# Ten weight slots instead of nine, and a loop body of five experts instead of three

## The edit

The ring of slots gets a tenth slot, `area(16, 16)`, where the cross attention's probabilities and values lay. Its first load (unit 9) stands between those of unit 4 and unit 5, and waits for the last product with the values (`s_pv` at the count that `cross_stage` notes in `cross_heads`). The small tiles of the experts' stage that lay in `area(16)` to `area(31)` move to other places. Ten slots and six units repeat after five items, so the first loop has five items in its body and five rounds (items 1 to 25), and the tail starts at item 26. The loops of ACT and DVE keep their form.

```diff
-MSLOTS = 9
-TRIPLES = 6
+MSLOTS = 10
+ROUND = 5
+ROUNDS = 5
...
+        cross_heads = []
...
                 att_count[key] += HEADS
+            cross_heads.append(att_count["pv"])
...
-        gu_s = [area(16 + b, 1) for b in range(2)]
-        hid = area(18, 2).rearrange("p (k n) -> p k n", n=CAP)
-        xg = area(20, 2).rearrange("p (k n) -> p k n", n=CAP)
-        ys = area(22, 2)
-        selt = area(24, 1)
+        gu_s = [area(42 + b, 1) for b in range(2)]
+        hid = area(59, 2).rearrange("p (k n) -> p k n", n=CAP)
+        xg = area(44, 2).rearrange("p (k n) -> p k n", n=CAP)
+        ys = area(61, 2)
+        selt = area(63, 1)
         rows_s = area(57, 2)
-        sel = area(25, 1)[:, 0:NT * CAP].rearrange("p (t n) -> p t n", t=NT)
-        selw = area(26, 1).rearrange("p (t n) -> p t n", t=NT)
-        g_s, u_s, sg, gs = (area(27 + k, 1).rearrange("p (b n) -> p b n", b=2) for k in range(4))
-        gt = area(31, 1)
+        sel = area(46, 1)[:, 0:NT * CAP].rearrange("p (t n) -> p t n", t=NT)
+        selw = ssq[:, :].rearrange("p (t n) -> p t n", t=NT)
+        g_s, u_s, sg, gs = (a.rearrange("p (b n) -> p b n", b=2) for a in (flat[:, 2048:2048 + S], flat[:, 2048 + S:2048 + 2 * S], root[:, :], rstd[:, :]))
+        gt = area(36, 1)
...
-        slots = [area(0, 16), at_hid, spare[:, :], ring01, ring23, at_whi, at_wlo, at_ht, at_hm]
+        slots = [area(0, 16), at_hid, spare[:, :], ring01, ring23, at_whi, at_wlo, at_ht, at_hm, area(16, 16)]
...
-        TAIL = 3 * TRIPLES + 1
+        TAIL = ROUND * ROUNDS + 1
...
-        def in_triple(t, j, l):
+        def in_round(t, j, l):
             n = PER * j + l
-            return t * (3 * PER // MSLOTS * 16) + (16 * (n // MSLOTS + 1) + AHEAD.get(n % MSLOTS, 0))
+            return t * (ROUND * PER // MSLOTS * 16) + (16 * (n // MSLOTS + 1) + AHEAD.get(n % MSLOTS, 0))
...
             load(sp, 4)
+            sp.wait_ge(s_pv, cross_heads[0])
+            load(sp, 9)
             sp.wait_ge(pre_done, N_PRE)
             load(sp, 5)
...
-            with sp.Fori(0, TRIPLES) as t:
-                for j in range(3):
+            with sp.Fori(0, ROUNDS) as t:
+                for j in range(ROUND):
                     for l in range(PER):
                         n = PER * (2 + j) + l
-                        sp.wait_ge(moe_used, t * (3 * PER) + (PER + n - MSLOTS + 1))
-                        load_unit(sp, bass.ds(t * 3 + (2 + j), 1), l, n % MSLOTS)
+                        sp.wait_ge(moe_used, t * (ROUND * PER) + (PER + n - MSLOTS + 1))
+                        load_unit(sp, bass.ds(t * ROUND + (2 + j), 1), l, n % MSLOTS)
...
-            with pe.Fori(0, TRIPLES) as t:
-                for j in range(1, 4):
-                    item(t * 3 + j, lambda l, j=j: (place(j, l), in_triple(t, j, l)))
+            with pe.Fori(0, ROUNDS) as t:
+                for j in range(1, ROUND + 1):
+                    item(t * ROUND + j, lambda l, j=j: (place(j, l), in_round(t, j, l)))
```

## What the kernel has to compute

```python
top_v, top_i = lax.top_k(logits, TOP_K)          # TOP_K = 4 of N_EXPERTS = 32
top_w = jax.nn.softmax(top_v, axis=-1)
...
gu = xb @ w_gate_up[e] + b_gate_up[e]
gate = jnp.minimum(gu[:, :D_EXPERT], SWIGLU_LIMIT)
up = jnp.clip(gu[:, D_EXPERT:], -SWIGLU_LIMIT, SWIGLU_LIMIT)
glu = gate * jax.nn.sigmoid(SWIGLU_ALPHA * gate)
return ((up + 1.0) * glu) @ w_down[e] + b_down[e]
```

## Baseline

| What | Value |
|---|---|
| three runs | 2478.58, 2484.46, 2484.59 us, median 2484.46 us |
| the profiled execution's own time | 2483.02 us |
| its span, first to last instruction | 2481.2 us |
| PE busy | 2425.2 us, 98% of the span |
| DMA share, mean over the span | 69.7% of 16 engines |
| DMA in the slices from 248 to 1116 us | over 0.9 of 16 engines, about 431 GB/s |
| granted TensorE clock | 0.999 |

### One profiled run, no edit

One profiled execution on the slowest core, in us unless ns is written; L12 is line 12 of the kernel. 1 busy time (PEld: TensorE's weight loads), 2 busy tenths in 40 slices (PEclk: granted clock), 3 DMA queues, 4 the chain that ended last, 5 costly groups with the idle time before them and its releaser, 6 DMA issues.

```text
span 2481.2 us, 49721 instructions
## 1 busy us (share of the span) xinstructions
PE 2425.2 (98%) x19512; PEld 1978.1 (80%) x19512; DVE 1434.4 (58%) x2911; ACT 1048.1 (42%) x1850; POOL 0.2 (0%) x4
## 2 busy tenths in 40 slices
PE   8999999999999999999999999999999999999998
PEld 7997555555555555558999988999999999999998
DVE  6763333333332323328876687667777676688766
ACT  5452222222222222216754466445454554467544
POOL 0000000000000000000000000000000000000000
PEclk9999999999999999999999999999999999999999
DMA  7476999999999999996355542555655355544553
GB/s 277 157 283 279 428 431 431 431 431 431 432 432 431 431 431 432 431 431 250 132 196 193 187 156 88 187 187 187 218 183 170 130 199 197 190 165 162 203 188 102
DMA packets 71332, 676.19 MB, mean 273 GB/s; under 512 B 8480, under 2 KB 8736, under 8 KB 15648
## 3 DMA queue, kind: packets, MB, share of 16 engines
q1 hardware_dynamic: 71200, 674.33, 69.7%
HBM read 662.76 MB, written 1.05 MB: 268 GB/s over the span
## 4 chain that ended last, share of the span: by engine, by line
PE 79%; DMA 14%; ACT 3%; DVE 3%; issue 1%; SPq 0%; DVEq 0%; ACTq 0%
DMA moe_w<-wdn 12%; PE bank L2968 11%; PE bank_pair L2986 7%; PE bank_pair L323 7%; PE bank_pair L324 7%; PE bank_pair L325 7%; PE bank_pair L2104 6%; PE bank_pair L2105 6%; PE bank_pair L2106 6%; PE bank L323 4%; PE bank L325 4%; PE bank L324 4%; PE bank L2951 1%; PE bank_pair L2975 1%; DMA ring<-post 1%
## 5 line engine op out<-in xcount | busy, mean ns | idle before, releaser
L288 ACT ACTIVATE w_hi<-ring 128x1024 fp32r<-128x1024 f32 (+1 forms) x486 | 496.1, 1051 | 442.3 <-PE bank_pair L2106 204.6
L295 DVE TENSOR_TENSOR w_lo<-ring,w_hi 128x1024 fp32r<-128x1024 f32 (+1 forms) x488 | 581.8, 1217 | 159.2 <-ACT w_hi L288 158.7
L2104 PE MATMUL bank_pair<-ht,w_hi 128*128 128x256 f32 x1349 | 373.9, 278 | 0.2 <-DVE big L2179 0.2
L2105 PE MATMUL bank_pair<-ht,w_lo 128*128 128x256 f32 x1344 | 372.8, 277 | 0.0
L2106 PE MATMUL bank_pair<-ht,w_hi 128*128 128x256 f32 x1344 | 372.5, 277 | 0.0
L2968 PE MATMUL bank<-moe_w,big 128*64 128x256 f32 x2432 | 274.7, 381 | 0.0
L3183 DVE TENSOR_SCALAR big<-bank_pair,big 128x64 f32<-128x64 f32 x256 | 60.9, 280 | 339.0 <-PE bank_pair L2975 339.0
L2106 PEld LDWEIGHTS bank_pair<-ht,w_hi 128*128 128x128 f32 x1344 | 253.6, 189 | 0.0
L2104 PEld LDWEIGHTS bank_pair<-ht,w_hi 128*128 128x128 f32 x1349 | 253.0, 188 | 0.8 <-issue 0.3
L2105 PEld LDWEIGHTS bank_pair<-ht,w_lo 128*128 128x128 f32 x1344 | 252.3, 188 | 0.1
L2968 PEld LDWEIGHTS bank<-moe_w,big 128*64 128x64 f32 x2432 | 170.1, 137 | 92.2 <-issue 7.3
(11 more groups left out here) (429 smaller groups left out, 4620.9 us busy)
## 6 DMA issues: line engine op xcount, KB each, us to landing
ring<-post SPq DMA_DIRECT2D x213, 1024.0 KB, 4.8
moe_w<-wgu SPq DMA_DIRECT2D x76, 2048.0 KB, 24.3
moe_w<-wdn SPq DMA_DIRECT2D x38, 2048.0 KB, 24.6
big<-wgu SPq DMA_DIRECT2D x26, 2048.0 KB, 25.2
ring<-wgu SPq DMA_DIRECT2D x19, 2048.0 KB, 21.1
spare<-wdn SPq DMA_DIRECT2D x19, 2048.0 KB, 24.4
ring<-pre SPq DMA_DIRECT2D x27, 1024.0 KB, 4.8
spare<-wgu SPq DMA_DIRECT2D x7, 2048.0 KB, 22.3
```

The costliest lines, as they stand in the source:

```text
L288: act.activation(w_hi[:, u % SR, cs], ring[:, u % R, cs], ACT.Copy).then_inc(ph.hi, 1)
L295: dve.tensor_tensor(w_lo[:, u % SR, cs], ring[:, u % R, cs], f32(w_hi[:, u % SR, cs]), ALU.subtract).then_inc(ph.lo, 1)
L2104: pe.matmul(o[:, c0:c1], wh[:, k, cs], ht[:, k, c0:c1], start=(k == 0), stop=False, skip_group_check=True)
L2105: pe.matmul(o, wl[:, k, cs], ht[:, k, :], start=False, stop=False, skip_group_check=True)
```

## On the chip

Change in run time: +0.19%.

| What | Before | After |
|---|---|---|
| median, us (lowest to highest) | 2478.69 (2476.01 to 2484.89), 20 runs | 2482.58 (2480.07 to 2491.66), 20 runs |
| ratio after / before | | 1.0019, 95% interval 1.0012 to 1.0026 |
| profiled execution, us | 2483.02 | 2488.95 |
| its span, us | 2481.2 | 2487.1 |
| granted TensorE clock | 0.999 | 0.995 |

The time lies in the forecast's range and under the 0.3% named there, but 20 runs a side tell more than that: the change is a small loss, 4 to 5 us, where a gain of 1.5 us was forecast. The two profiled executions stand 5.9 us apart, so the profile of after shows a little more than the medians do.

A forecast was written before the change was run, and what follows sets the result against it. The prediction took weight transfers to bound the experts' stage, with PE having time to spare. From 2483.02 us it took 4.86 for the slot and added 3.3 for fetches: 2481.5 us, range 2475 to 2490.

The forecast's parts named there:

- The slot: Experts' stage: unit 9, loaded early into the tenth slot, leaves the transfers 4.86 us less to move.
- The first hole: Empty transfer time from 205.6 to 209.0 us, at least 3.5 us, to be filled by unit 9.
- the second hole: Empty transfer time from about 225 to 227.4 us, at least 2 us, also expected to be filled.
- The moved tiles: Experts' stage: small tiles keep shapes and engines, so moving them costs nothing.
- The body is fetched anew: PE's first loop: the five-item body, eight packets, is fetched every round, 35 packets more.
- The cost of a fetch to the transfers: Experts' stage: 35 instruction fetches lengthen the transfers by 2.0 to 4.6 us, taken as 3.3 us.
- The stall: PE's four branches back: each waits 3.1 us for its fetch, 12.4 us in all, hidden behind transfers.
- The rival that ends on the slower side: PE's four loop branches stall longer than PE can spare; at 7 us each 2492 us; chance 0.17.
- The cover: PE's spare time in the experts' stage, 17.2 us in all, hiding stalls up to 4.3 us each.
- The tail gets no hole: Stage's tail on six slots: the transfer queue had no hole there and gets none.
- The signs named ahead: Changed profile: PE gaps of some 3 us at four places, chain leaving PE later, item 31 starting 1.5 us earlier.
- a sign of being wrong: Experts' stage: DMA share under 1.0 between 228 and 1115 us would mean the forecast is wrong.

The follow-up runs named there:

- without the loop: Changed kernel with ten slots, PE's items 1 to 25 written out instead of looped; 2481.32 us against 2478.87 for the kernel before.
- the kernel with 16 packets: Changed kernel with ten slots for five written-out items, then nine slots from unit 30 and a three-item body; 2473.55 us against 2478.09 before.
- the two rings: Changed kernel with its ten slots split, eight for gate and up, two for down, and a two-item body; 2479.77 us against 2478.44 before.
- half of each load: Changed kernel with every load from unit 10 on bringing only half its unit; 2481.83 us, one run.
- nine slots, body of six: Kernel before, with only PE's first loop body lengthened to six items, run three times; 2483.70 us against 2478.87.

## Afterwards

### Why the prediction was wrong

**The slot: right.** The 4.86 us is there wherever nothing takes it back: in the changed kernel itself unit 20 lands 5.2 us earlier as a mean (283.37 instead of 288.58), the first steps are 5.2 us earlier at the end without the loop, and the last landing is 3.7 earlier in the kernel with 16 packets. The first hole and the issue at 198.26 came as worked out; the second hole was forecast as filled and stays for the most part. **The moved tiles: right**, an item is 27.63 us as before.

**The body is fetched anew: right**, with 9 and 10 packets a round where 8 were forecast, 43 more in all in place of 35. The Trainium skill ("Runtime: NRT & Kernel Launch", section "Instruction fetch mechanics") gives TensorE room for 2048 instructions, refilled in blocks of 256. The same section of the Trainium skill has a taken branch wait for a fetch when its target isn't "in the current 2-page window". The trace agrees on the wait, 4.65 to 4.79 us. On the window the runs differ, as bodies of some 1250 and 1670 instructions, five to seven packets, stay; and if size alone decides, they differ on the room too, as some 1760 are fetched anew. There the measurement decides.

**The cost of a fetch to the transfers: mis-sized, 3.3 us where the runs show 6.9 for 35.** The 0.06 to 0.13 us a packet were taken from moved bytes, a mean over the 16 engines, and that mean was right (0.08 and 0.09). But a load has landed only with its last step, and that is 0.196 us later per packet there, and 0.16 in the kernel with 16 packets. With it alone the sum would have been 2483.02 - 4.86 + 6.9 = 2485.1, a loss of 2 us, which is what the kernel without the loop shows (2.0 us at the end of its stage, ratio 1.0009).

**The stall: the step that failed outright.** It was taken as 3.1 us, from the smallest transfers, and nothing was put on the time behind it. The gap is 4.7 us, and PE comes back at half its clock (0.50), which adds 1.7 to 2.8 us: 7.0 us a branch, over the 4.3 us at which the forecast said that its cover is gone. The rival that ends on the slower side named this place, a price of 7 us and a loss; it had 0.17. That the time still lies in the range is owed to the range's reach into this rival, and not to the forecast's mechanism.

**The cover: also mis-sized, in the other direction.** The forecast counted PE's 18.8 us up to the start of item 31 and missed the 3.1 us of waits inside that item, so 21.9 us up to the end of before's stage. The gaps alone, 18.8 us, would have stayed under it. With the slow clock they are 27.8: 27.8 - 21.9 = 5.9 us, less the 0.4 us by which item 1 starts earlier, so 5.5 us against 5.4 measured. On before's profiled 2483.02 us that is 2488.5, where after's execution took 2488.95. So the rival was right in its mechanism, and its 2492 us was too high, as it went by the smaller cover.

**The tail gets no hole: wrong in the changed kernel.** From 930 to 992 us 5% of the transfers' time is missing. The reading is that PE, held back by its stalls, has units in stock when the slots fall to six, as in the two rings. Here it cost nothing at the end, since PE ends the stage; the kernel without the loop has no such hole.

**The signs named ahead.** Four gaps put to issue, 144.5 to 145.7 us apart (141 forecast): right in number and place, though longer than the 3 us named. The chain that leaves PE late, and item 31 1.5 us earlier: wrong, 8.5 later, with the chain on PE to the end of the stage, which was the sign named for the slower rival. The stages behind moved with the end of this one (5.4 of 5.9 us). The share of the weights' queue from 228 to 1115 us went from 100.6% to 99.9%, just under the 1.0 that was named as a sign of being wrong, through the tail's hole.

### What to carry to other kernels

Before a loop's body is made longer, count its instructions (and its items) against the longest body that the trace shows to run without fetches after its first round; past the edge each branch costs the fetch and the slow clock after it, and each fetched packet holds back the loads. Price anything that disturbs a load by the last of its landing steps, not by the mean of the bytes. A ring may have a slot more for the items written out and fall back to a shorter pattern in the loop, if the change comes where the queue is deep.

### What the runs showed of the hardware

- A branch back to a body that didn't stay stops PE for 4.65 to 4.79 us with the DMA engines full (changed kernel), and for 4.25 to 4.54 us with them at 0.35 to 0.38 in the gap (half of each load).
- After such a gap (534.22 to 538.90 us) the granted clock was 0.50, 1.2 GHz, from 541 to 544 us and 1.00 again from 547 to 550; behind the four gaps the first 64 products took 8.7 to 9.9 us instead of 7.06.
- Bodies of some 1250 (three items) and 1670 instructions (four) stay, counted by the trace's records; bodies of some 1760, 1920 and 2080 (five items each) are fetched in every round.
- With 27 more instruction packets (nine slots, body of six) the first step of the stage's last load was 0.1 us late and its last step 5.3 us.
